# A hybrid decoder layer on one core: the index scores of the prompt joined with those of the samples, on four 64x64 tiles

### What is the reference?

```python
def indexer_topk(qi, wi, ki, q_pos, topk):
    s = jnp.einsum('bthd,bsd->bths', qi, ki) * (IDX_DIM ** -0.5)          # 16 heads of width 64
    score = jnp.einsum('bths,bth->bts', jax.nn.relu(s), wi * (IDX_HEADS ** -0.5))
    score = jnp.where(key_pos <= q_pos, score, -jnp.inf)
    _, idx = lax.top_k(score, topk)                                       # 256 of 2052, or 64 of 256
...
# one layer: h = rmsnorm(x); p = h @ w_in; the index scores; sparse attention; a short convolution;
# gates; @ w_pa, w_pb, w_o; then relu(h @ w_mlp_in)^2 @ w_mlp_out; rmsnorm
```

### What does the change do?

The first four prompt heads are multiplied in the middle of the projection, behind the second half of pair 2, and the next four behind the first half of pair 3; the other eight stand in the stage after pair 3, between the turning of the first two requests' keys. The relu of a prompt head has four buffers (there were two), its product two banks (there were four). The layout of the sample queries moves from ScalarE and a DMA to VectorE, four copies for each pair. The two 512-column products of a request go to four 64x64 tiles of TensorE: contraction rows e, output columns e xor c. The head sums of a request write the two halves of the output columns, one for each 512 keys. The scores of the new keys of all requests are made in one go. Keys are turned two requests ahead, the head sum follows one request behind, and ScalarE takes one of the copies at the end.

```diff
-        rl = view(uv, 0, [2, 512])
-        rlp = view(uv, 1024, [2, 3 * P])
+        rl, rln = view(uv, 0, [2, 2, 512]), uv[0:ID, 2048:2048 + NS]
+        rlp = sb("rlp", [P, 4, 3 * P], at=place["knrep"])
...
+            def prompt_scores(h):
+                r, j = ID * (h % 2), h // 2
+                if h % 4 == 0:
+                    pe.wait_ge(S["win_evac"], h // 4 + 1)
+                if h == 0:
+                    pe.wait_ge(S["kin_copied"], 2)
+                elif h == 1:
+                    pe.wait_ge(S["wc_copied"], 1)
+                else:
+                    pe.wait_ge(S["pscore_relu"], h - 1)
+                b = 5 - h % 2
+                pe.matmul(bank(b, 0, P), qiT[r:r + ID, j, 0:P], kiT[r:r + ID, 0:P], start=True, stop=True)
+                pe.matmul(bank(b, P, SEQ), qiT[r:r + ID, j, P:SEQ], kiT[r:r + ID, 0:SEQ],
+                          start=True, stop=True).then_inc(S["pscore_done"], 1)
+            for h in range(4):
+                prompt_scores(h)
             win_half(3, 0)
             tab(6)
             tab(7)
+            for h in range(4, 8):
+                prompt_scores(h)
             win_half(3, 1)
-            pe.wait_ge(S["win_evac"], 4)
-            pe.wait_ge(S["tab_copied"], H)
-            pe.wait_ge(S["wc_copied"], 1)
-            for h in range(IH):
-                r, j = ID * (h % 2), h // 2
-                if h >= 4:
-                    pe.wait_ge(S["pscore_relu"], h - 3)
-                pe.matmul(bank(4 + h % 4, 0, P), qiT[r:r + ID, j, 0:P], kiT[r:r + ID, 0:P], start=True, stop=True)
-                pe.matmul(bank(4 + h % 4, P, SEQ), qiT[r:r + ID, j, P:SEQ], kiT[r:r + ID, 0:SEQ],
-                          start=True, stop=True).then_inc(S["pscore_done"], 1)
-            pe.wait_ge(S["qs_copied"], 4)
-            pe.wait_ge(S["pscore_relu"], IH)
             def turn_keys(b):
                 pe.wait_ge(pages_in[b], 16)
                 for c in range(2):
                     at = 2 * b + c
-                    if at >= 3:
-                        pe.wait_ge(S["kp_copied"], at - 2)
+                    if at < 2:
+                        pe.wait_ge(S["tab_copied"], H - 1 + at)
+                    else:
+                        pe.wait_ge(S["kp_copied"], at - 1)
                     for g in range(4):
-                        m = transpose(bank(4 + at % 3, g * P, P), rawk[b][:, 4 * c + g, :])
+                        m = transpose(bank(6 + c, g * P, P), rawk[b][:, 4 * c + g, :])
                     m.then_inc(S["kp_turned"], 1)
-            def scores(b, c):
-                at = 3 * b + c
-                if at >= 2:
-                    pe.wait_ge(S["sscore_relu"], at - 1)
-                if c < 2:
-                    pe.wait_ge(S["kp_copied"], 2 * b + 2)
-                for e in range(2 if c < 2 else 1):
-                    r = ID * e
-                    rhs = kiP[r:r + ID, b % 2, 512 * c:512 * c + 512] if c < 2 else kiT[0:ID, SEQ + DT * b:SEQ + DT * b + DT]
-                    m = pe.matmul(PM[r:r + ID, at % 2, 0:rhs.shape[1]], qs2[r:r + ID, b].rearrange("p h t -> p (h t)"), rhs,
-                                  start=True, stop=True)
-                m.then_inc(S["sscore_done"], 1)
-            def combine(b, c):
-                at = 3 * b + c
-                pe.wait_ge(S["sscore_relu"], at + 1)
-                if c < 2:
-                    m = pe.matmul(bank(2 + c, 0, 512, 2 * NS), Wc[:, b, :], rl[:, at % 2, :], start=(b == 0), stop=(b == DB - 1))
-                else:
-                    m = pe.matmul(bank(7, 0, DT, NS), Wc[0:ID, b, 0:NS], rl[0:ID, at % 2, 0:DT], start=(b == 0), stop=(b == DB - 1))
+            def scores(b):
+                pe.wait_ge(S["kp_copied"], 2 * b + 2)
+                if b >= 2:
+                    pe.wait_ge(S["sscore_relu"], 2 * b - 2)
+                q = qs2[:, b].rearrange("p h t -> p (h t)")
+                for c in range(2):
+                    for e in range(2):
+                        r, o = ID * e, ID * (e ^ c)
+                        m = pe.matmul(PM[o:o + ID, 4 * (b % 2) + c, :], q[r:r + ID, :], kiP[r:r + ID, b % 2, 512 * c:512 * c + 512],
+                                      start=True, stop=True)
+                    m.then_inc(S["sscore_done"], 1)
+            def combine(b):
+                pe.wait_ge(S["sscore_relu"], 2 * b + 2)
+                for c in range(2):
+                    m = pe.matmul(PM[ID * c:ID * c + ID, 2 + c, :], Wc[:, b, :], rl[:, b % 2, c, :], start=(b == 0), stop=(b == DB - 1))
                 m.then_inc(S["scomb_done"], 1)
             turn_keys(0)
+            for h in range(8, IH):
+                prompt_scores(h)
+            turn_keys(1)
+            pe.wait_ge(S["wc_copied"], 1)
+            pe.wait_ge(S["qs_copied"], 4)
+            pe.wait_ge(S["pscore_relu"], IH)
             for b in range(DB):
-                if b + 1 < DB:
-                    turn_keys(b + 1)
-                scores(b, 0)
-                scores(b, 1)
-                combine(b, 0)
-                scores(b, 2)
-                combine(b, 1)
-                combine(b, 2)
+                scores(b)
+                if b == 0:
+                    for i in range(DB):
+                        m = pe.matmul(bank(3, DT * i, DT, ID), qs2[0:ID, i].rearrange("p h t -> p (h t)"),
+                                      kiT[0:ID, SEQ + DT * i:SEQ + DT * i + DT], start=True, stop=True)
+                    m.then_inc(S["snew_done"], 1)
+                if b + 2 < DB:
+                    turn_keys(b + 2)
+                if b:
+                    combine(b - 1)
+            pe.wait_ge(S["snew_relu"], 1)
+            for i in range(DB):
+                m = pe.matmul(bank(3, ID, DT, NS), Wc[0:ID, i, 0:NS], rln[:, DT * i:DT * i + DT], start=(i == 0), stop=(i == DB - 1))
+            m.then_inc(S["snew_done"], 1)
+            combine(DB - 1)
             pe.wait_ge(S["consts_in"], 16)
             pe.wait_ge(S["ptf_ready"], 1)
             pe.wait_ge(S["kp_copied"], 2 * DB)
             pe.matmul(bank(5, 0, NPG), const("rall", NS), ptf[:], start=True, stop=True).then_inc(S["spread_done"], 1)
-            pe.wait_ge(S["scomb_added"], 3)
+            pe.wait_ge(S["scomb_added"], 4)
...
+            def prompt_relu(h):
+                act.wait_ge(S["pscore_done"], h + 1)
+                if h >= 4:
+                    act.wait_ge(S["pscore_acc"], h - 3)
+                act.activation(rlp[:, h % 4, :], bank(5 - h % 2, 0, 3 * P), ACT.Relu).then_inc(S["pscore_relu"], 1)
+            for h in range(4):
+                prompt_relu(h)
             highs(3 * UNIT + 8)
             table_out(6)
             table_out(7)
+            for h in range(4, 8):
+                prompt_relu(h)
             evac(3, qi[3])
...
-            act.wait_ge(S["win_evac"], 4)
-            act.dma_start(qswap[0:ID], qiT[ID:P, :, SEQ:TOK]).then_inc(S["qs_moved"], 16)
-            act.dma_start(qswap[ID:P], qiT[0:ID, :, SEQ:TOK]).then_inc(S["qs_moved"], 16)
-            by = qs2[:].rearrange("p b (j e) t -> p e j b t", e=2)
-            own = qiT[:, :, SEQ:TOK].rearrange("p j (b t) -> p j b t", b=DB)
-            swapped = qswap.rearrange("p j (b t) -> p j b t", b=DB)
-            for half, e, src in ((0, 0, own), (1, 1, own), (0, 1, swapped), (1, 0, swapped)):
-                if src is swapped:
-                    act.wait_ge(S["qs_moved"], 32)
-                for j in range(H):
-                    m = copy(by[ID * half:ID * half + ID, e, j], src[ID * half:ID * half + ID, j])
-                m.then_inc(S["qs_copied"], 1)
-            for h in range(IH):
-                act.wait_ge(S["pscore_done"], h + 1)
-                if h >= 2:
-                    act.wait_ge(S["pscore_acc"], h - 1)
-                act.activation(rlp[:, h % 2, :], bank(4 + h % 4, 0, 3 * P), ACT.Relu).then_inc(S["pscore_relu"], 1)
-            for at in range(3 * DB):
-                n, rows = (512, P) if at % 3 < 2 else (DT, ID)
+            for h in range(8, IH):
+                prompt_relu(h)
+            for i in range(4):
+                act.wait_ge(tabs[i], 32)
+            for at in range(2 * DB):
+                b, c = at // 2, at % 2
                 act.wait_ge(S["sscore_done"], at + 1)
-                if at >= 2:
-                    act.wait_ge(S["scomb_done"], at - 1)
-                act.activation(rl[0:rows, at % 2, 0:n], bank(at % 2, 0, n, rows), ACT.Relu).then_inc(S["sscore_relu"], 1)
+                if b >= 2:
+                    act.wait_ge(S["scomb_done"], b - 1)
+                act.activation(rl[:, b % 2, c, :], bank(4 * (b % 2) + c), ACT.Relu).then_inc(S["sscore_relu"], 1)
+                if at == 1:
+                    act.wait_ge(S["snew_done"], 1)
+                    act.activation(rln, bank(3, 0, NS, ID), ACT.Relu).then_inc(S["snew_relu"], 1)
+            act.wait_ge(S["scomb_done"], DB)
+            copy(sc2[:, 0:512], bank(2, rows=2 * NS)).then_inc(S["scomb_added"], 1)
...
-            for h in range(IH):
```

(71 more changed lines are left out.)

### Where does the old version spend its time?

The page is one execution under the profiler, slowest core; times in us unless marked ns, Lnnn a source line. Parts: engine busy times, 40 slices in busy tenths (PEclk is TensorE's granted clock), DMA queues, the critical chain, the costliest instruction groups (busy, mean ns, idle before and its releaser), DMA issues.

```text
span 1837.4 us, 32490 instructions
## 1 busy us (share of the span) xinstructions
PE 1777.5 (97%) x13691; PEld 1712.5 (93%) x13691; DVE 1035.2 (56%) x1139; ACT 689.2 (38%) x847; POOL 589.1 (32%) x463
## 2 busy tenths in 40 slices
PE   8979999998899999999999999999999999999996
PEld 6946999998888899999999999999999999999996
DVE  5145999779989641155546554454444554455444
ACT  4443444443444455433333332233333332333321
POOL 2812778877877666800133000000000000000131
PEclk9989999999999999999999999999999999999998
DMA  6812555898879995464444454444444444444441
GB/s 235 259 42 70 162 160 188 298 328 279 305 255 319 322 334 173 146 235 161 161 161 159 167 170 166 160 161 163 168 170 162 160 161 165 171 168 160 161 162 72
DMA packets 74786, 349.92 MB, mean 190 GB/s; under 512 B 9902, under 2 KB 12150, under 8 KB 53656
## 3 DMA queue, kind: packets, MB, share of 16 engines
q1 hardware_dynamic: 50496, 270.43, 43.6%
q0 software_dynamic: 19584, 71.31, 10.9%
q10 hardware_dynamic: 4600, 6.67, 1.0%
HBM read 339.45 MB, written 8.80 MB: 190 GB/s over the span
## 4 chain that ended last, share of the span: by engine, by line
PE 85%; DVE 10%; POOL 2%; issue 1%; ACT 1%; DMA 1%; POOLq 0%; ACTq 0%; DVEq 0%
PE PM L433 19%; PE PM L435 18%; PE PM L434 18%; PE PM L413 8%; PE PM L415 7%; PE PM L414 7%; PE PM L398 2%; DVE kv L1387 1%; DVE lg L1392 1%; DVE VL L1382 1%; PE PM L758 1%; POOL VL L1636 1%; PE PM L585 1%; PE PM L594 1%; DVE mask L1281 1%
## 5 line engine op out<-in xcount | busy, mean ns | idle before, releaser
L837 ACT ACTIVATE WH<-wring 128x2048 fp32r<-128x2048 f32 (+1 forms) x163 | 307.3, 1885 | 682.4 <-PE PM L435 678.6
L1527 DVE TENSOR_TENSOR WL<-wring,WH 128x2048 fp32r<-128x2048 f32 x159 | 364.6, 2293 | 340.8 <-ACT WH L837 340.8
L413 PE MATMUL PM<-hH,VH 128*128 128x288 f32 x1408 | 428.6, 304 | 23.4 <-DVE VL L1382 12.3
L1636 POOL TENSOR_TENSOR VL<-wring,VH 128x512 fp32r<-128x512 f32 x292 | 382.4, 1316 | 209.2 <-ACT VH L837 204.8
L414 PE MATMUL PM<-hL,VH 128*128 128x288 f32 x1408 | 418.5, 297 | 0.0
L415 PE MATMUL PM<-hH,VL 128*128 128x288 f32 x1408 | 416.9, 296 | 0.0
L433 PE MATMUL PM<-XH,WH 128*128 128x288 f32 x1280 | 379.2, 296 | 1.5 <-DVE WL L1534 1.5
L433 PE MATMUL PM<-YH,WH 128*128 128x288 f32 x1280 | 378.9, 296 | 0.0
L434 PE MATMUL PM<-YL,WH 128*128 128x288 f32 x1280 | 377.6, 295 | 0.0
L434 PE MATMUL PM<-XL,WH 128*128 128x288 f32 x1280 | 377.6, 295 | 0.0
L435 PE MATMUL PM<-XH,WL 128*128 128x288 f32 x1280 | 376.3, 294 | 0.0
(11 more groups left out here) (258 smaller groups left out, 1624.2 us busy)
## 6 DMA issues: line engine op xcount, KB each, us to landing
wring<-w_in SPq DMA_DIRECT2D x176, 512.0 KB
wring<-w_mlp_in SPq DMA_DIRECT2D x64, 1024.0 KB
wring<-w_mlp_out SPq DMA_DIRECT2D x64, 1024.0 KB
wring<-w_o SPq DMA_DIRECT2D x16, 1024.0 KB
wring<-w_pb SPq DMA_DIRECT2D x8, 1024.0 KB
wring<-w_pa SPq DMA_DIRECT2D x8, 1024.0 KB
x_store<-zB SPq DMA_DIRECT2D x1, 2304.0 KB, 8.1
xT<-x_store SPq DMA_DIRECT2D x1, 2304.0 KB, 11.5
```

The source lines that it names most:

```text
L413: pe.matmul(out, vh, hH[:, k, :], start=(k == 0), stop=False)
L837: return act.activation(out, in_, ACT.Copy, **kw)
L1527: dve.tensor_tensor(WL[:, i % 2], wring[:, i % 2], WH[:, i % 2], ALU.subtract).then_inc(S["wl_ready"], 1)
L1636: pool.tensor_tensor(VL[:, u % 4], r, VH[:, u % 4], ALU.subtract).then_inc(S["vl_pool"], 1)
```

### What were the times without the change?

| | |
|---|---|
| time, median of three | 1844.66 us (1839.91 to 1847.01) |
| the profiled execution | 1839.17 us, span 1837.4 us |
| busy share of the span | PE 97%, PEld 93%, DVE 56%, ACT 38%, POOL 32% |
| chain that ended last | PE 85%, DVE 10%, POOL 2% |
| mean granted TensorE clock | 0.987 |

### What happened to the run time?

Run time went down by 1.5%.

The kernel with the change took 1814.43 us in the median (1812.28 to 1818.88) against 1842.93 us before (four executions; the 1844.66 above is the median of the first three): a ratio of 0.9847, 95% interval 0.9819 to 0.9875, or 28 us less. The profiled executions have spans of 1837.4 and 1812.7 us, 24.7 us apart.

What follows compares the result with a forecast made beforehand. TensorE was taken to bound the kernel, with pair 4 and top-k waiting for the stage between pairs 3 and 4. 18 - 4 + 6.8 + 6 - 6, some 21, plus 4 gave 25 us: 1819 us, between 1809 and 1832.

Steps and rivals of the forecast that it cites:

- the largest term: Stage between pairs 3 and 4: eight requests on overlapping tiles save about 18 us of TensorE time.
- The tiles: Requests: four products at once take 0.93 us, head sums side by side 1.0; a request costs 3.0 us, was 5.25.
- if only the tiles failed to overlap: Fallback case for the requests' matmuls: 15 us come back and the time is 1834 us; no chance given.
- The reason given for the overlap: Value rows: 32 instructions on 32 columns take 1.08 us, 0.034 each, where a 128-column pass alone takes about 0.13.
- Filling the pipeline: Start of the requests: 4 us taken back, as keys of requests 1 to 3 wait behind last head sums and masks.
- turns under the heads: Stage between pairs 3 and 4: turns now fall under the prompt heads, 4 us more gained.
- 18 for the requests: Stage between pairs 3 and 4: the saving of about 18 us over eight requests, before 4 for pipeline filling.
- The early heads: Eight prompt heads leave the stage between pairs 3 and 4, at VectorE's 0.85 us each: 6.8 us gained.
- TensorE standing between the halves of pairs 2 and 3: Projection: two banks and the evacuation hold up each group of four heads, about 6 us lost.
- The queries: Start of the stage after pair 3: the wait for the queries' DMA goes, about 6 us gained.
- The danger named: Clock stays lower through heads and requests: a request 6 us, pair 3 some 13 more, 1856 us; no chance given.

### Why was the prediction right, and where a step missed?

The forecast was 1819 us, between 1809 and 1832; the kernel took 1814.4 us, a ratio of 0.9847 (0.9819 to 0.9875) to before. Direction, size and the mechanism of the largest term were right. That the sum came so near is in part luck: several of its terms were off, in opposite directions.

The main cause of the gain is that the matmuls of a request overlap on tiles of their own, in the stage between pairs 3 and 4, in which TensorE makes the index scores while the rest of the projection waits. The stage went from 67.5 to 35.4 us, against 7.7 us lost ahead of it. From the last head sum of the prompt to pair 4 it went from 44.7 to 24.7 us: 12.8 of these 20.0 are the tiles, as with them alone undone the stretch is 37.5 us, and the other 7.2 come, by difference, with the new order of the requests. From the evacuation of pair 3 to the last head sum it went from 22.1 to 10.2 us: 5.1 of this is that the first sum starts earlier, with the layout of the sample queries on VectorE in place of ScalarE and a DMA, and 6.8 that eight heads stand there instead of sixteen.

Undone alone, the tiles cost 13.2 us (1827.7 us), the layout 12.1 (1826.6), and the early heads 1.8 (1816.2), which can't be told from nothing. With all three undone the kernel took 1838.0 us, 0.9986 of the time before.

**The tiles: right, and a little too large.** The forecast was 3.0 us for a request instead of 5.25, with products and head sums in half their time, and 15 us lost if only the tiles failed to overlap. A request took 3.05 us, products 1.02, turns 1.02, head sums 1.01, each behind the other without a gap; with the tiling undone it took 4.74, and the kernel 13.2 us more. The reason given for the overlap was a row of another stage of the kernel, where matmuls on 32 output columns went at 0.034 us each. It carried over to 64 columns. The Trainium skill says in "TensorEngine Tiling (Array Packing)", Key Properties, that different tiles can execute weight loads and matmuls in parallel; the trace agrees for the matmuls, with the same eight instructions at 1.02 us on four tiles and 1.86 on two. The Trainium skill warns in "TensorEngine Tiling (Array Packing)", Performance Considerations, that the copy out of PSUM may become the limit after a fourfold speedup of TensorE. Here, where the products went 1.8 times as fast, it did not: two relus of 0.60 us on ScalarE and two key copies of 0.69 on VectorE a request stay under 3.05.

**Filling the pipeline, and turns under the heads: off, and they cancel.** The forecast took off 4 us for filling the pipeline and added 4 for turns that fall under the heads. With 18 for the requests that made 18 us between the last head sum and pair 4; measured were 20.0. Filling cost at most the 1.4 us that TensorE waited for keys whose copy stands behind the last sum on VectorE; from there it worked through the requests without a gap. The first two requests' turns, the first products and those of the new keys were done by then.

**The early heads: missed.** The forecast gave the move of eight prompt heads 6.8 us inside the stage and took off 6 for TensorE standing between the halves of pairs 2 and 3. Measured were 6.8 inside and 7.7 ahead. With the eight heads put back into the stage the kernel took 1816.2 us, a ratio of 0.9863 (0.9843 to 0.9884), which can't be told from the change. The step that failed is what the 6 us were made of. TensorE stood for only 2.2 us; about 3.4 are the heads' own products, which cost nothing where VectorE sets the pace and cost their full time in the projection, where TensorE does; the rest goes with the clock, which was 0.58 for 4 us after the first wait. The turns under the heads are not the move's: with all sixteen heads in the stage it is also 24.7 us from the last head sum to pair 4. The pace of 0.85 us a head was right, but not its working: the 13.59 us of VectorE that were divided by sixteen also hold the mask work, and the 0.85 is the distance of two sums in the chain of waits (106.19 to 107.04 us).

**The queries: the wait was right, what follows it was left out.** The forecast took 6 us, the wait for the DMA that lay between the evacuation of pair 3 and the first relu. The first head sum now starts 3.5 us behind the evacuation instead of 8.5, a gain of 5.1. Put back alone, the layout cost 12.1. The wait is there, 7.6 us, and worth 5.2; but TensorE, busy 0.4 us in it, came out at a clock of 0.50, and the heads then went at 1.1 us each, at TensorE's and ScalarE's pace, where VectorE's sums set 0.85 with the change. The kernel before kept 0.85 at the same clock, with four banks for the products, of which the change left two; whether that is the reason no run tests. With the relus put ahead of ScalarE's copies it still took 1824.8 us: the DMA issues and 4.3 us of copies held the scores up, and the clock was at its lower level until 130.2 us. How much of the 12 is the clock, the banks and ScalarE's work stays open.

**The danger named: it lay on the other side.** The strongest way to a slower kernel was the lower clock staying through heads and requests. The kernel before had a clock of 0.72 over its heads; the change has 1.00 over the whole stage, in which TensorE waits 1.5 us at the longest, and 0.58 only for 4 us ahead of it.

**What the sum held without saying so.** Of the 2.25 us that a request was to lose, the overlap of the tiles was 1.93; the rest is the new order. With the tiling undone a request takes 4.74 us instead of 5.25. Of these 0.51, 0.36 are the scores of the new keys (0.21 and 0.15 a request), which now stand in two batches of 1.0 and 0.6 us. The order gave more than that in the change, 7.2 us, as it also moves the first turns and products under the head sums and the mask work out of the way. With tiles, heads and queries undone it brought the kernel about 2 us, as the heads on two banks at a clock of 0.50 took longer than before.

### What carries over to other kernels?

Small matmuls that follow each other are worth placing so that each has a tile, that is rows and output columns, of its own: four 64x64 products on four tiles took 1.02 us, on two tiles 1.86, and two head sums of 64 output columns 1.01 us on two halves, on one half 1.86. A change of the output partition, with the copies that read it, was 13 us here. A wait of a few microseconds on a path that feeds TensorE is priced with the clock that may follow it, by what the same work takes at the lower level, not by its length alone. Work moved out of a stage into a dense stretch of TensorE has to be charged with its own time on TensorE, and with the waits and the clock that it brings there; sixteen heads at once could not be told from eight and eight.

### What was not expected of the hardware?

The length of a wait did not tell the clock behind it. With the relus ahead of the copies, TensorE went on at a clock of 0.53 after a wait of 1.6 us. After a second wait of 2.9 us it was still at 0.54 in a stretch of 10.5 us in which it was busy for 10.44 (119.7 to 130.2 us). In the change, a wait of 1.2 us ahead of the third head was followed by 4 us at 0.58, and one of 0.97 us at the second group, one of 1.4 us ahead of the requests and one of 1.5 us ahead of pair 4 by a clock of 1.00. The wait ahead of pair 4, 1.5 or 1.6 us long, is there in each run that undoes a part: over the next 5 us the clock was 0.66 to 0.71 in four of them and 1.00 in the other two. What decides it is not shown here.
